# Prompt attention of a hybrid decoder layer: a pair's value products in two parts, output copies one step later

## The chip, the cores and the metric

The kernel runs on one core of a Trainium2 chip, as one program with one launch. The metric is the device time in microseconds; a comparison takes the median of several runs. The engines are named as in the profile: PE is TensorE (PEld its weight loads), DVE is VectorE, ACT is ScalarE, POOL is GpSimd and SP is SyncE, which here only issues DMAs.

## The reference, cut to what matters

The kernel computes one step of a decoder layer for 1024 prompt tokens and 64 sample tokens: a gated feed-forward half step, a mixer of latent attention (8 heads) and a linear recurrence, an output projection, and a second feed-forward half step. The change lies in the attention of the prompt tokens:

```
def block(args):                       # one block of 128 queries
    i, q_i, qr_i = args
    qpos = i * qb + jnp.arange(qb)
    s = _mla_scores(q_i, qr_i, ckv_f, kr_f)
    s = jnp.where((qpos[:, None] >= kpos[None, :])[None, None], s, NEG)
    p = jax.nn.softmax(s, axis=-1)
    return jnp.einsum('bhqk,bkr->bqhr', p, ckv_f)
...
y_mla = jnp.einsum('bshr,rhv->bshv', o_lat, w_uv).reshape(B, S, MLA_HEADS * MLA_V)
```

The kernel multiplies the latent rows by `w_uv` first, so that per head the values are 1024 x 64, and then needs, per head, scores (causal), exponentials, and probabilities times values, with the division by the row sums at the end.

## The kernel before, in words

The program is a row of stages that follow each other on the engines: feed-forward a, input projection, prompt attention (`mla_prompt`), sample attention, the recurrence, output projection, feed-forward b. Each engine has its own list of instructions, written out by hand in the source, and engines wait for each other by semaphores; there is no planner.

In `mla_prompt` the 1024 queries are 8 tiles of 128, and the keys are 8 blocks of 128; tile i sees the blocks 0 to i. For every head h (8) there are 8 steps i. In step i:

- PE issues `scores(h, i + 1)` (L2306) into one of two pairs of PSUM banks (in step 7 those of tile 0 of the next head), then, in steps 0 to 2, one piece of the next head's queries and keys (`piece`, L2288 and L2292), then `turn(h, i)` (L2320): i + 1 transpositions of the probabilities of tile i. The turn waits for the exponentials of tile i and for the copies of the turn before.
- DVE adds the causal mask to the scores of tile i + 1 (L2537), takes the negative maxima (L2539), and copies up to four turned blocks of tile i to PT (L2548).
- ACT copies the other turned blocks (L2463), then takes the exponentials of tile i + 1 (L2434), which also give the row sums.

Two tiles, 2m and 2m + 1, make a pair m. `pv(h, m)` (L2334) multiplies the pair's turned probabilities by the values: the even tile on the left 64 columns of the array, the odd one on the right 64 columns, key block by key block, 4m + 3 products in all, accumulated in bank 6 of PSUM. Each product is two PE instructions in the trace, so the groups show as x6, x14, x22 and x30. `pv(h, m)` stands in step 2m + 2 behind the turn; that of pair 3 stands in step 0 of the next head. ACT copies the pair's result out in the same step, behind the exponentials (`out`, L2472). With pair 3 ACT also sends the row sums to memory (`send_row_sums`, L2479); POOL loads them back spread over the partitions (L2616), multiplies the head's outputs by them (L2620) and stores the head (L2624). In the last head the pieces are replaced by work for the sample tokens (`queries`, `turn_queries`, `latent_queries`, `turn_page_group`).

PT has four slots, so the copies of a tile wait until the products of the pair two back are done (`o_done`).

Of the kernel before, what the change touches and what calls it, by code (L numbers as in the profile page):

```python
# [30 lines left out]
NTP = TP // P  # L31
# [5 lines left out]
H, HD = 8, 64  # L37
# [2159 lines left out]
def mla_prompt(nc, S, blk, lat, A, y_mlaT, rl_dram, inputs, sems, before, late, first):  # L2197

    QD = HD + ROPE
    NQP = NTP // 2  # L2200
    used = first.used
    with ExitStack() as ctx:
# [3 lines left out]
        def sem(name):  # L2206
            return Sem(nc, sems, "mp_" + name, used)
# [15 lines left out]
        t_done, o_done, y_made = sem("t_done"), sem("o_done"), sem("y_made")  # L2223
        pt_act, pt_dve = Later(v_act, NTP // 2), Later(v_dve, NTP // 2)
# [5 lines left out]
        def heads(body):  # L2230

            for h in range(H):
                body(h, h % 2, h + 1 < H)
# [5 lines left out]
        def half(par):  # L2239

            return slice(HD * par, HD * par + HD)
# [5 lines left out]
        def slot(h, i):  # L2247

            return 2 * (i // 2 % 2) + i % 2
# [23 lines left out]
        def _(pe):  # L2273
            def piece(h, u, j):

                if not (known(h, 1) and j == 0):
                    pe.wait_ge(pc_copied.h, pc_copied.at(h * NPC + j))
                if j == 1 or j == 2:
                    pe.wait_ge(roped.h, roped.at(h * 2 + j))
                if j == 0 and h < 2:  # L2280
                    pe.wait_ge(w_in[u].h, w_in[u].at(64))
                elif j == 0:
                    pe.wait_ge(I.consts_in.h, I.consts_in.at(I.CONSTS))
                c = slice((j % 2) * 512, (j % 2) * 512 + 512)
                if j < 2:
                    for a in range(2):
                        w = wq[:, u, a, :] if h < 2 else I.wq[:, a, h, :]
                        last = nc.tensor.matmul(ps[:, 7, :], w, lat[:, a, c], start=(a == 0), stop=(a == 1))  # L2288
                else:
                    w = wk[:, u, :] if h < 2 else I.wk[:, h * HD:(h + 1) * HD]  # L2290
                    for c in range(2):
                        last = nc.tensor.matmul(ps[c * HD:(c + 1) * HD, 7, :], w, lat[:, 2, c * 512:(c + 1) * 512], start=True,  # L2292
                                                stop=True, tile_position=(0, c * HD), skip_group_check=True)
                last.then_inc(pc_done.h, 1)

            def scores(h, u, i):
                G = h * NTP + i
                if i == 0:
                    pe.wait_ge(pc_copied.h, pc_copied.at(h * NPC + NPC))
                    pe.wait_ge(roped.h, roped.at(h * 2 + 2))  # L2300
                if not known(G, 2):
                    pe.wait_ge(p_made.h, p_made.at(G - 1))
                n = (i + 1) * P
                for c in range(0, n, 512):
                    w = min(512, n - c)
                    last = nc.tensor.matmul(ps[:, 2 * (i % 2) + c // 512, :w], qT[:, u, i * P:(i + 1) * P], kT[:, u, c:c + w],  # L2306
                                            start=True, stop=True)
                last.then_inc(s_done.h, 1)

            def turn(h, i):  # L2310
                G = h * NTP + i
                pe.wait_ge(p_made.h, p_made.at(G + 1))
                if not known(G, 1):
                    pe.wait_ge(pt_dve.h, pt_dve.at(G))
                if i == 0 and not known(h, 1):
                    pe.wait_ge(pt_act.h, pt_act.at(h * 4))
                elif i >= 5:
                    pe.wait_ge(pt_act.h, pt_act.at(h * 4 + i - 4))
                for j in range(i + 1):
                    last = nc.tensor.transpose(ps[:, 4 + j // 4, (j % 4) * P:(j % 4 + 1) * P], Pb[:, i % 2, j * P:(j + 1) * P], S.ident[:])  # L2320
                last.then_inc(t_done.h, 1)

            def pv(h, m):

                pe.wait_ge(pt_dve.h, pt_dve.at(h * NTP + 2 * m + 2))
                if m >= 2:
                    pe.wait_ge(pt_act.h, pt_act.at(h * 4 + 2 * m - 2))
                if h >= 1:
                    pe.wait_ge(y_made.h, y_made.at((h - 1) * NQP + m + 1))
                for j in range(2 * m + 2):  # L2330
                    for par in range(2):
                        i = 2 * m + par
                        if j <= i:
                            last = nc.tensor.matmul(ps[half(par), 6, m * P:(m + 1) * P], V[:, j, h * HD:(h + 1) * HD], PT[:, slot(h, i), j, :],  # L2334
                                                    start=(j == 0), stop=(j == i), tile_position=(0, HD * par), skip_group_check=True)
                last.then_inc(o_done.h, 1)

            pe.wait_ge(wv_in.h, wv_in.at(16))
            before.values(pe)
# [15 lines left out]
            def queries():  # L2355
                pe.wait_ge(I.consts_in.h, I.consts_in.at(I.CONSTS))
                for a in range(2):
                    w = I.wq[:, a, :, :QD].rearrange("p (j s) c -> p s j c", s=2)
                    for s in range(2):
                        last = nc.tensor.matmul(ps[TS * s:TS * s + TS, 7, :4 * QD].rearrange("p (j c) -> p j c", c=QD), lat[:, a, TP:T],  # L2360
                                                w[:, s], start=(a == 0), stop=(a == 1), tile_position=(0, TS * s), skip_group_check=True)
                last.then_inc(I.q_done.h, 1)

            def turn_queries():
                pe.wait_ge(I.q_roped.h, I.q_roped.at(1))
                for j in range(4):
                    last = nc.tensor.transpose(ps[:QD, 7, j * P:(j + 1) * P], I.qs[:, j, :], S.ident[:])
                last.then_inc(I.qt_done.h, 1)

            def latent_queries():  # L2370
                pe.wait_ge(I.qn_made.h, I.qn_made.at(1))
                for h in range(H):
                    last = nc.tensor.matmul(ps[:, 0, h * TS:(h + 1) * TS], I.wukT[:, h, :], I.qnT[:, h, :], start=True, stop=True)
                last.then_inc(I.ql_done.h, 1)
# [10 lines left out]
            def body(h, u, has_next):  # L2385

                for i in range(NTP):
                    if i + 1 < NTP:
                        scores(h, u, i + 1)
                    elif has_next:  # L2390
                        scores(h + 1, 1 - u, 0)
                    if has_next and i < NPC:
                        piece(h + 1, 1 - u, i)
                    if not has_next and i == 0:
                        queries()
                    if not has_next and i == 3:
                        turn_queries()
                    if not has_next and i == 7:
                        latent_queries()
                    turn(h, i)  # L2400
                    if not has_next and i == 7:
                        turn_page_group(0)
                    if i >= 2 and i % 2 == 0:
                        pv(h, i // 2 - 1)
                    elif i == 0 and h >= 1:
                        pv(h - 1, NQP - 1)
            heads(body)
            for k in range(1, 4):
                turn_page_group(k)
            pv(H - 1, NQP - 1)  # L2410

        @blk.scalar
        def _(act):
# [77 lines left out]
            def body(h, u, has_next):  # L2491
                for i in range(NTP):
                    if has_next and i < NPC:
                        copy_piece(h + 1, 1 - u, i)
                    if not has_next and i == 7:
                        copy_latent()
                    if i >= 4:
                        pt(h, i)
                    if i + 1 < NTP:
                        exps(h, i + 1)  # L2500
                    elif has_next:
                        exps(h + 1, 0)
                    if i >= 2 and i % 2 == 0:
                        out(h, i // 2 - 1)
                    elif i == 0 and h >= 1:
                        out(h - 1, NQP - 1)
                        send_row_sums(h - 1)
                    if not has_next and i == 0:
                        copy_queries()
                    if not has_next and i == 3:  # L2510
                        copy_nope()
                    if not has_next and i in (4, 5):
                        copy_rope(2 * i - 8)
                        copy_rope(2 * i - 7)
# [1837 lines left out]
```

## Time and profile before

| | before |
|---|---|
| median of 3 runs | 2378.47 us (2376.24 to 2378.83) |
| the profiled execution | 2370.88 us, span 2368.3 us |
| PE busy | 2281.4 us, 96% of the span |
| PEld busy | 2022.1 us, 85% |
| DVE busy | 1563.6 us, 66% |
| ACT busy | 1025.5 us, 43% |
| POOL busy | 457.8 us, 19% |

Busy times are from the profiled execution and are shares of its span. The recorded end of a matmul is modelled, so the time between two groups of matmuls is read from their starts; an idle time that the record names ahead of a group is counted from the modelled end.

### The profile page before, as it was taken

How to read it: one execution, taken by the hardware profiler on the slowest of the kernel's cores; microseconds unless marked ns; L12 is line 12 of the kernel's file. 1: busy time of each engine (PE TensorE's matmuls, PEld its weight loads, DVE VectorE, ACT ScalarE, POOL GpSimd, SP SyncE). 2: the span in 40 equal slices, each digit the busy share in tenths (PEclk: the TensorE clock that was granted, in tenths of full speed). 3: DMA queues.
4: the chain of work that ended last, by engine and by line, in shares of the span. 5: the costliest groups of instructions: out<-in, count | busy, mean ns of one | idle time of the engine just before them, and what ended most of it. 6: DMA issues, size and time to landing. Idle time of an engine off the chain costs nothing.

```text
span 2368.3 us, 52206 instructions
## 1 busy us (share of the span) xinstructions
PE 2281.4 (96%) x21030; PEld 2022.1 (85%) x21030; DVE 1563.6 (66%) x2616; ACT 1025.5 (43%) x1839; POOL 457.8 (19%) x452
## 2 busy tenths in 40 slices
PE   7999999999999999999998999997999999999997
PEld 7999999988888788856567898786999999998886
DVE  6776766665686756766644666747777766675577
ACT  6333333355454747544543353524433333345442
POOL 4222200001025102101110132446223300000105
PEclk9999999999999999999999999998999999999999
DMA  4465532378555444533332122434455533349652
GB/s 165 145 220 193 189 104 84 121 246 279 184 185 184 126 121 110 153 71 81 72 83 106 44 71 72 166 117 153 156 192 186 198 127 112 104 148 329 200 176 108
DMA packets 322577, 348.28 MB, mean 147 GB/s; under 512 B 49921, under 2 KB 220754, under 8 KB 321570
## 3 DMA queue, kind: packets, MB, share of 16 engines
q1 hardware_dynamic: 259650, 286.40, 38.1%
q10 hardware_dynamic: 60576, 53.65, 6.7%
q0 software_dynamic: 2112, 4.89, 0.8%
q8 instruction: 167, 2.74, 0.5%
q14 instruction: 72, 0.59, 0.1%
HBM read 245.91 MB, written 98.44 MB: 145 GB/s over the span
## 4 chain that ended last, share of the span: by engine, by line
PE 79%; DVE 9%; issue 5%; ACT 4%; DMA 1%; POOL 1%; SPq 1%; ACTq 0%; POOLq 0%; DVEq 0%
PE ps_b L763 19%; PE ps_a L763 18%; PE ps_a L470 7%; PE ps_b L470 6%; PE ps_pj L1541 4%; PE ps_rk L3253 4%; PE ps_wo L4075 4%; PE ps_mp L2306 2%; PE ps_pj L1523 2%; PE ps_mp L2334 2%; PE ps_rk L3349 1%; PE ps_mp L2320 1%; PE ps_rk L3263 1%; PE ps_mp L2288 1%; PE ps_rk L3401 1%
## 5 line engine op out<-in xcount | busy, mean ns | idle before, releaser
L763 PE MATMUL ps_b<-X_b,W_b 128*128 128x272 f32 x3696 | 466.7, 289 | 8.9 <-DVE X_b L1036 7.8
L763 PEld LDWEIGHTS ps_b<-X_b,W_b 128*128 128x128 f32 x3696 | 465.2, 189 | 10.3 <-DVE X_b L1036 8.0
L763 PE MATMUL ps_a<-X_a,W_a 128*128 128x272 f32 x3696 | 466.7, 289 | 5.6 <-DVE X_a L1036 2.4
L763 PEld LDWEIGHTS ps_a<-X_a,W_a 128*128 128x128 f32 x3696 | 464.9, 189 | 7.5 <-DVE G_a L1093 3.4
L470 PE MATMUL ps_b<-W_b,H_b 128*128 128x512 f32 x924 | 214.8, 389 | 1.0 <-DVE H_b L1122 1.0
L470 PE MATMUL ps_a<-W_a,H_a 128*128 128x512 f32 x924 | 215.3, 389 | 0.0
L470 PEld LDWEIGHTS ps_b<-W_b,H_b 128*128 128x128 f32 x924 | 173.3, 188 | 37.4 <-DVE W_b L1075 1.4
L470 PEld LDWEIGHTS ps_a<-W_a,H_a 128*128 128x128 f32 x924 | 173.2, 188 | 35.8
L844 ACT ACTIVATE W_b<-wraw_b 128x512 fp32r<-128x512 f32 x154 | 95.8, 629 | 164.2 <-PE ps_b L763 64.3
L844 ACT ACTIVATE W_a<-wraw_a 128x512 fp32r<-128x512 f32 x154 | 95.8, 629 | 164.0 <-PE ps_a L763 64.1
L1075 DVE TENSOR_TENSOR W_b<-wraw_b,W_b 128x512 fp32r<-128x512 f32 x154 | 118.5, 775 | 69.5 <-ACT W_b L844 69.5
L1075 DVE TENSOR_TENSOR W_a<-wraw_a,W_a 128x512 fp32r<-128x512 f32 x154 | 112.5, 736 | 69.5 <-ACT W_a L844 69.5
L1075 DVE TENSOR_TENSOR W_a<-T_a,W_a 128x512 fp32r<-128x512 f32 x88 | 73.2, 832 | 46.4 <-ACT W_a L844 46.3
L1235 POOL TENSOR_TENSOR hraw_a<-hraw_a 128x512 f32<-128x512 f32 x44 | 67.2, 1528 | 183.7 <-DMA hraw_a<-in_ffa_w_down 181.1
L1235 POOL TENSOR_TENSOR hraw_b<-hraw_b 128x512 f32<-128x512 f32 x44 | 67.4, 1531 | 182.4 <-DMA hraw_b<-in_ffb_w_down 179.8
L1075 DVE TENSOR_TENSOR W_b<-T_b,W_b 128x512 fp32r<-128x512 f32 x88 | 71.8, 816 | 45.7 <-ACT W_b L844 45.5
L1541 PE MATMUL ps_pj<-xhi_pj,whi_pj 128*128 128x288 f32 (+1 forms) x336 | 94.1, 334 | 0.0
L844 ACT ACTIVATE G_a<-ps_a 128x544 f32<-128x544 f32 x66 | 41.2, 624 | 121.6 <-PE ps_a L763 121.6
L844 ACT ACTIVATE G_b<-ps_b 128x544 f32<-128x544 f32 x66 | 41.2, 624 | 121.0 <-PE ps_b L763 120.9
L1541 PE MATMUL ps_pj<-xhi_pj,wlo_pj 128*128 128x288 f32 (+1 forms) x336 | 91.6, 327 | 0.0
L844 ACT ACTIVATE W_a<-T_a 128x512 fp32r<-128x512 f32 x88 | 55.3, 628 | 83.8 <-PE ps_a L763 70.4
L1541 PE MATMUL ps_pj<-xlo_pj,whi_pj 128*128 128x288 f32 (+1 forms) x336 | 91.6, 327 | 0.0
(528 smaller groups left out, 4135.7 us busy)
## 6 DMA issues: line engine op xcount, KB each, us to landing
hraw_a<-hidden SPq DMA_DIRECT2D x77, 256.0 KB, 3.6
hraw_b<-hidden SPq DMA_DIRECT2D x77, 256.0 KB, 3.7
wraw_pj<-in_w_in SPq DMA_DIRECT2D x28, 512.0 KB, 3.7
wraw_a<-in_ffa_w_gate SPq DMA_DIRECT2D x22, 512.0 KB, 4.7
wraw_a<-in_ffa_w_up SPq DMA_DIRECT2D x22, 512.0 KB, 4.6
hraw_a<-in_ffa_w_down SPq DMA_DIRECT2D x22, 512.0 KB, 5.6
down_sums<-hraw_a SPq DMA_DIRECT2D x11, 1024.0 KB, 6.4
wraw_a<-down_sums SPq DMA_DIRECT2D x44, 256.0 KB, 2.9
```

The lines of the kernel that those rows point to most:

```text
L470: last = nc.tensor.matmul(ps[:, banks_of(i)[a], :], hidden(s, hp)[:, a * P:(a + 1) * P], W[:, n % WC, wp, :], start=(i != 2 and j == 0 and ...
L763: last = nc.tensor.matmul(ps[:, bank + p, :PIECE], W[:, n % WC, wp, k * P:(k + 1) * P], operand(i, xp)[:, k, p * PIECE:(p + 1) * PIECE], s ...
L844: return nc.scalar.activation(out, src, ACT.Copy)
L1075: V.tensor_tensor(W[:, n % WC, 1, :], source(n), W[:, n % WC, 0, :].bitcast(F32), ALU.subtract).then_inc(Q.w_split.h, 1)
L1235: G_.tensor_tensor(hraw[:, out, :512], hraw[:, a, :512], hraw[:, b, :512], ALU.subtract).then_inc(Q.d_made.h, 1)
L1523: last = nc.tensor.matmul(ps[:r, mla_bank(b, n), :MLA_COLS], x[:, 2 * j + kk, cols], w[:, s % 2, kk * MLA_COLS:(kk + 1) * MLA_COLS], start ...
L1541: last = nc.tensor.matmul(ps[:, bank, :c], w[:, s % 2, k * P:(k + 1) * P], x[:, k, o:o + c], start=(k == 0 and n == 0), stop=(k == KD - 1 ...
L2288: last = nc.tensor.matmul(ps[:, 7, :], w, lat[:, a, c], start=(a == 0), stop=(a == 1))
L2306: last = nc.tensor.matmul(ps[:, 2 * (i % 2) + c // 512, :w], qT[:, u, i * P:(i + 1) * P], kT[:, u, c:c + w], start=True, stop=True)
L2334: last = nc.tensor.matmul(ps[half(par), 6, m * P:(m + 1) * P], V[:, j, h * HD:(h + 1) * HD], PT[:, slot(h, i), j, :], start=(j == 0), stop ...
L3253: return mm(out[pair_rows(k)], lhsT[pair_rows(k)], rhs[pair_rows(k)], start=start, stop=stop, tile_position=(W * k, W * k), skip_group_che ...
L4075: last = nc.tensor.matmul(ps[:, out_bank(t) + c, :], a[:, s, k, :], b[:, k, c * 512:(c + 1) * 512], start=(k == 0 and n == 0), stop=(k == ...
```

## The change

The products of a pair are issued in two parts. Part 0 takes the key blocks 0 to m, part 1 the key blocks m + 1 to 2m + 1. Part 0 stays in step 2m + 2 (for pair 3: step 0 of the next head), part 1 is issued one step later, behind the turn of that step. ACT's copy of the pair, and the send of the row sums with that of pair 3, move one step later too. Part 0 now waits for the output copy of the pair before it (`y_made`), where the whole group waited for the copy of the same pair of the head before; part 1 waits for ACT's copies to PT in pairs 2 and 3. After the last head both parts of the last pair follow each other.

```diff
-            def pv(h, m):
-
-                pe.wait_ge(pt_dve.h, pt_dve.at(h * NTP + 2 * m + 2))
-                if m >= 2:
+            def pv(h, m, part):
+
+                if part == 0:
+                    pe.wait_ge(pt_dve.h, pt_dve.at(h * NTP + 2 * m + 2))
+                if part == 0 and h + m >= 1:
+                    pe.wait_ge(y_made.h, y_made.at(h * NQP + m))
+                if part == 1 and m >= 2:
                     pe.wait_ge(pt_act.h, pt_act.at(h * 4 + 2 * m - 2))
-                if h >= 1:
-                    pe.wait_ge(y_made.h, y_made.at((h - 1) * NQP + m + 1))
-                for j in range(2 * m + 2):
+                for j in range(part * (m + 1), (part + 1) * (m + 1)):
                     for par in range(2):
                         i = 2 * m + par
                         if j <= i:
                             last = nc.tensor.matmul(ps[half(par), 6, m * P:(m + 1) * P], V[:, j, h * HD:(h + 1) * HD], PT[:, slot(h, i), j, :],
                                                     start=(j == 0), stop=(j == i), tile_position=(0, HD * par), skip_group_check=True)
-                last.then_inc(o_done.h, 1)
+                if part == 1:
+                    last.then_inc(o_done.h, 1)
...
-                    if i >= 2 and i % 2 == 0:
-                        pv(h, i // 2 - 1)
-                    elif i == 0 and h >= 1:
-                        pv(h - 1, NQP - 1)
+                    if i >= 2:
+                        pv(h, i // 2 - 1, i % 2)
+                    elif h >= 1:
+                        pv(h - 1, NQP - 1, i)
...
-            pv(H - 1, NQP - 1)
+            for part in range(2):
+                pv(H - 1, NQP - 1, part)
...
-                    if i >= 2 and i % 2 == 0:
+                    if i >= 2 and i % 2 == 1:
                         out(h, i // 2 - 1)
-                    elif i == 0 and h >= 1:
+                    elif i == 1 and h >= 1:
                         out(h - 1, NQP - 1)
                         send_row_sums(h - 1)
```

## Rows read from the trace of the kernel before

**Rows 1.** Windows: start and end, length, busy us (instructions) by engine, clock, DMA.

```profile
1004.00:1191.60 187.60, 181.30 (x1183) 112.26 (x1182) 114.14 (x220) 90.94 (x228) 26.13 (x37) 1.00 0.36 76
```

**Rows 2.** Timeline of PE, one head: start us, us, engine, line, operation, count.

```profile
1074.49 0.27 PE L2320 MATMUL ps_mp<-ident,Pb_mp 128*128 128x128 f32 x1
1074.69 1.97 PE L2334 MATMUL ps_mp<-PT_mp,V_mp 128*64 128x128 f32 x30
...
1081.24 0.55 PE L2320 MATMUL ps_mp<-ident,Pb_mp 128*128 128x128 f32 x3
1081.72 0.66 PE L2334 MATMUL ps_mp<-PT_mp,V_mp 128*64 128x128 f32 x6
1082.31 1.35 PE L2306 MATMUL ps_mp<-kT_mp,qT_mp 128*128 128x512 f32 x4
1083.49 0.60 PE L2320 MATMUL ps_mp<-ident,Pb_mp 128*128 128x128 f32 x4
1083.93 1.46 PE L2306 MATMUL ps_mp<-kT_mp,qT_mp 128*128 128x512 f32 x4
1085.82 0.77 PE L2320 MATMUL ps_mp<-ident,Pb_mp 128*128 128x128 f32 x5 [0.44 <-DVE PT_mp L2548]
1086.52 1.09 PE L2334 MATMUL ps_mp<-PT_mp,V_mp 128*64 128x128 f32 x14
1087.54 1.77 PE L2306 MATMUL ps_mp<-kT_mp,qT_mp 128*128 128x512 f32 x4
1089.15 0.82 PE L2320 MATMUL ps_mp<-ident,Pb_mp 128*128 128x128 f32 x6
1089.81 1.88 PE L2306 MATMUL ps_mp<-kT_mp,qT_mp 128*128 128x512 f32 x4
1091.97 0.98 PE L2320 MATMUL ps_mp<-ident,Pb_mp 128*128 128x128 f32 x7 [0.28 <-ACT Pb_mp L2434]
1092.88 1.53 PE L2334 MATMUL ps_mp<-PT_mp,V_mp 128*64 128x128 f32 x22
1094.34 0.49 PE L2306 MATMUL ps_mp<-kT_mp,qT_mp 128*128 128x128 f32 x2
1094.66 1.06 PE L2320 MATMUL ps_mp<-ident,Pb_mp 128*128 128x128 f32 x8
1095.56 0.60 PE L2306 MATMUL ps_mp<-kT_mp,qT_mp 128*128 128x256 f32 x2
1095.99 1.88 PE L2288 MATMUL ps_mp<-lat,wq_si 128*128 128x512 f32 x4
```

**Rows 3.** Timeline of DVE and ACT, the same head, around tile 7.

```profile
1091.73 0.30 DVE L2537 TENSOR_TENSOR ps_mp<-ps_mp,causal_mp 128x128 f32<-128x128 f32 x1 [0.35 <-PE ps_mp L2306]
...
1092.06 1.22 DVE L2539 TENSOR_REDUCE nm_mp<-ps_mp 128x1 f32<-128x1024 f32 x1
...
1092.98 0.49 ACT L2463 ACTIVATE PT_mp<-ps_mp 128x384 f32<-128x384 f32 x1 [1.07 <-PE ps_mp L2320]
...
1093.37 1.11 ACT L2434 ACTIVATE Pb_mp<-ps_mp,nm_mp 128x1024 f32<-128x1024 f32 x1
...
1094.37 0.20 ACT L2434 ACTIVATION_READ_ACCUMULATOR Pb_mp<-ps_mp,nm_mp 128x1 f32 x1
```

**Rows 4.** Timeline of ACT, the same head, exponentials of tile 3 and output copy.

```profile
1082.58 0.69 ACT L2434 ACTIVATE Pb_mp<-ps_mp,nm_mp 128x512 f32<-128x512 f32 x1
1083.16 0.19 ACT L2434 ACTIVATION_READ_ACCUMULATOR Pb_mp<-ps_mp,nm_mp 128x1 f32 x1
1083.26 0.27 ACT L2472 ACTIVATE yb_mp<-ps_mp 128x128 f32<-128x128 f32 x1
```

**Rows 5.** Timeline of PE in the last head.

```profile
1171.93 0.55 PE L2320 MATMUL ps_mp<-ident,Pb_mp 128*128 128x128 f32 x3 [0.61 <-ACT Pb_mp L2434]
```

**Rows 6.** Timeline: the send of a head's row sums and POOL's product with them.

```profile
1076.76 0.37 ACTq L2479 DMA_DIRECT2D row_sums<-rl_mp  x1
...
1092.41 1.26 POOL L2620 TENSOR_TENSOR yb_mp<-yb_mp,rlb_mp 128x512 f32<-128x512 f32 x1 [4.48 <-DMA rlb_mp<-row_sums]
```

## The prediction, made before the change was run

> **What bounds the kernel now.** I read first the busy time of the stage the change touches, then its order of time on PE, then the same stretch on DVE and ACT, then who waits for the row sums. Prompt attention takes 187.60 us of the span of 2368.3; PE is busy for 181.30 of them and the granted clock is 1.00, the 2.4 GHz level [rows 1]. So PE sets the stage, 6.3 us are idle by the record, and nothing outside the stage is edited: what PE gains or loses here moves the end by as much, because the sample stage's first instructions follow on PE directly.
>
> In the order of time [rows 2] a head is one repeated pattern. In step i PE issues the scores of tile i+1, turns tile i (i+1 transpositions), and in even steps issues a pair's value products. PE waits in two places of a head: ahead of the turn of tile 4 (x5) and of tile 6 (x7). I price them from starts, since the recorded ends of matmuls lag. The scores of tile 5 start at 1083.93 and take six blocks of 0.215 (256 keys took 1095.56 to 1095.99 = 0.43), so PE could go on at 1085.22 and goes on at 1085.82: 0.60 lost. The scores of tile 7 start at 1089.81, eight blocks are 1.72, PE could go on at 1091.53 and goes on at 1091.97: 0.44 lost. After a wait the first transposition is also 0.06 slower (below). **1.15 us a head** are to be had there, and no more. Both waits end with the exponentials of the same tile: scores, mask and maximum on DVE, exponential on ACT, turn.
>
> **What the change moves, and its price.** No product, copy or DMA is added or removed. Of a pair's 2m+2 key blocks, the upper half moves from step 2m+2 to step 2m+3, behind the turn there.
>
> *The change of array shape.* Products use two halves of 64 columns, scores and turns the full array. From starts [rows 2]:
> - Turns followed by scores: x4 0.44, x6 0.66, x8 0.90, so 0.11 each. The single turn ahead of x30 products takes 1074.49 to 1074.69 = 0.20: 0.09 more. (x5 takes 0.70 = 0.55 + 0.09 + 0.06 and x7 0.91 = 0.77 + 0.09 + 0.05; the last terms are the slower start after a wait.)
> - Products: x6 0.59, x14 1.02, x22 1.46 for 2, 4 and 6 key blocks: 0.22 a block, and 0.15 once per group.
> - Scores behind products: 640 keys 1.18 against 5 x 0.215 = 1.075; 896 keys 1.61 against 1.505; 128 keys 0.32 against 0.215: each 0.105 more.
>
> A group of products thus costs 0.09 + 0.15 + 0.105 = **0.345 us beyond its blocks**, whatever its size. Today there are 4 groups a head; the second parts make 4 more (3 in the first head, which has no head before it; the very last part follows its first part directly), 31 in all: 31 x 0.345 = 10.7 us. Both ends: nothing, if a second part, half of which wait for no semaphore, enters without these gaps; 0.345 if it is the change of shape. I take 0.345: the turns and scores also wait for semaphores, and x4, x6 and x8 show no gap between them.
> Two statements of the Trainium skill go opposite ways here. TensorE: Matmul & The Clock Gate (Step-by-step: what each phase is for) says the drain of one matmul overlaps the filling of the next, so that a stream pays only its columns; by that the 31 groups would add nothing and the sum would be that of the first rival below. TensorEngine Tiling (Array Packing) (Tiling Modes) says that a change of tiling mode drains the engine; this case's rows agree with it, by 0.345 a group.
>
> *The two waits.* From the end of tile 4's scores (1083.49) to its turn (1085.82) the chain takes 2.33. Then PE has: a wait at tile 3 (0.13, below), turn of tile 3 0.44 + 0.06 + 0.09, one block 0.22 + 0.15, scores of tile 5 0.105 + 1.29 = 2.48: covered. For tile 6 the chain takes 1089.15 to 1091.97 = 2.82, and PE has 0.66 + 0.09 + 0.44 + 0.15 + 0.105 + 1.72 = 3.17: covered. Tile 5 loses two blocks of cover; its chain lies between these two, some 2.58, and it keeps 0.55 + 0.09 + 0.44 + 0.15 + 0.105 + 1.505 = 2.84. So both waits go: **-1.15 a head**.
>
> *What is late next.* The turn of tile 7 has today just enough in front of it. Its chain from the end of the scores at 1091.53 [rows 2, 3]: mask starts 0.20 later (1091.73), maximum at 1092.06 for 1.22, exponential 0.03 later at the earliest (1093.31; it starts at 1093.37 behind ACT's copy of tile 6), 1.20 until the row sum is read (1093.37 to 1094.57), 0.05 to PE: 3.03. PE now fills it with 0.44 of wait, the turn of tile 6 0.91, x22 1.46 and the next head's first scores 0.32 = 3.13; 0.10 to spare. Then it has the turn 0.77 + 0.09, three blocks 0.66 + 0.15 and 0.32 = 1.99: a new wait of 1.04, with the slower start **+1.10 a head**. The copy of tile 6 on ACT does not hold it up: 0.77 + 0.20 + 0.49 = 1.46 after the scores, earlier than the maximum at 1.75. Behind the waiting turn are its copies and the moved second part.
> The turn of tile 3 starts at 1083.49; its probabilities are complete at 1083.16 + 0.19 = 1083.35 [rows 4], ready for PE at 1083.40. One block of 0.22 leaves its cover: 0.13 + 0.06 = **+0.19**.
>
> *The moved wait for the output copy.* A first part now waits for the copy of the pair before it. That copy stands on ACT right behind the exponential for which the turn ahead of the first part waits: 1083.26 + 0.27 = 1083.53, 0.18 after the probabilities [rows 4]. PE needs 0.05 and at least three transpositions, 0.33, from there (in step 0 a weight piece lies between): free. Were it late, everything behind it on PE would wait; at worst copy and latency, 0.27 + 0.20 a part. I take 0. The wait for the free slot of PT was for the pair two back; its second part now ends a step later, still ahead of the turn whose copy waits for it: no cost.
>
> *Row sums.* Their send (ACT's queue) moves with the copy to step 1, and behind it POOL's two broadcast loads, product and two stores. Send 1076.76, product 1092.41 [rows 6]: 15.7 us. The next send a head later needs only the loads; PE waits for none of it. In the last head the send leaves at the latest two steps in (6.75, as 1074.49 to 1081.24), and 187.60 / 8 - 6.75 = 16.7 us are left: covered; if not, ACT would hold the last copies by the difference. SP's page loads are not passed by anything.
>
> **The sum.**
> - First head: 3 x 0.345 - 1.15 + 1.10 + 0.19 = +1.2.
> - Six heads: 1.38 - 1.15 + 1.10 + 0.19 = +1.52 each, +9.1.
> - Last head: no weight pieces, so another wait, 0.61 by the record ahead of the turn of tile 2 (x3) [rows 5], 0.77 + 0.06 from starts by the same 0.16 of lag; x7 as before. The first gets 0.88 of products and 0.345 in front, the second as above: -0.83 - 0.50. The latent queries stand ahead of tile 7's turn, so no new wait. 4 x 0.345 - 1.33 = +0.05.
>
> Together **+10.3 us**. On the profiled execution, 2370.88 (span 2368.3), that is 2381.2; it ran 7.6 below the median of the runs shown, 2378.47. On that median: **2388.8 us**, 0.43% slower. 0.2% (4.8 us) is about what can be told from no change.
>
> **Rivals.**
> - *The second parts enter and leave without gaps* (same). Then the covers shrink too: ahead of tile 4 0.13 + 0.50 + 0.22 + 1.29 = 2.14 against 2.33 leaves 0.19 + 0.06; tile 6 has 0.66 + 0.44 + 1.72 = 2.82, just covered. A head: -1.15 + 1.10 + 0.19 + 0.25 = +0.39, seven of them +2.7, the last -1.33: +1.4, 2379.9. For it: the second parts of pairs 0 and 1 wait for nothing. Against it: every one of the present groups shows the gaps. The streaming rule named above stands beside this one. It would come under 4.8 us from a third of my price downwards.
> - *The moved products run wholly inside the present waits* (faster). Seven times 1.15 and 1.33 would come back: -9.4, 2369.1. That asks that the moved work with its changes of shape costs nothing new; it decides where what is added in a head (1.38 + 1.10 + 0.19 = 2.67 by the rows) stays under 1.15. For it: DVE and ACT are idle for much of the stage, and the waits do lie behind the moved parts. Against it: the spare time ahead of tile 7 is 0.10 and 0.65 of blocks is taken from it.
> - *The output copy ends late* (slower still). If a first part waited for 0.2 in each of its 31 places: +6, 2395. Against it 0.15 of spare at the tightest place (step 2).
>
> **Chances.** The forecast, slower by some 6 to 14 us: 0.72. Gaps free or nearly: 0.13. Faster: 0.05. Output copy late or the new wait larger: 0.10. The range goes from the first rival to near the last: 2380 to 2394, with 2385 to 2392 for the likeliest alone. Faster by over 0.2%: 0.05; within: 0.13; slower: 0.82.
>
> **What would show it.** Right: x5 and x7 turns without idle time; x8 turns with 0.9 idle by the record, released by ACT's exponential, in seven heads; the product groups of 8, 12 and 16 instructions each with 0.15 over 0.22 a block; scores after second parts 0.105 longer; the stage up from 187.6 to some 198 us. Wrong: a second part directly 0.11 behind its turn; an x8 turn without a wait; idle time ahead of products, released by ACT's output copy.

## The result, and the profile after

The changed kernel took 2386.41 us, the median of 8 runs, against 2377.48 for 8 runs of the kernel before beside it: a ratio of 1.0043, with a 95% interval of 1.0031 to 1.0054. That is slower by some 9 us (7 to 13 by the interval), where +10.3 was predicted, from a base 1 us higher.

The profiled execution took 2385.13 us (span 2382.6, granted clock 0.99 as before). From the first scores of prompt attention to the first transposition of the sample stage it took 197.9 us, against 188.0 before: +9.9. The span is longer by 14.3. Of the rest 2.5 lie ahead of the first scores, where no line was edited, and 1.9 behind the stage. The eight runs of the kernel before alone lie 7.6 apart, so only the stage is explained here.

The windows view of the stage between these two starts, before and after, with the columns of [rows 1], whose window is 0.4 shorter:

```profile
1003.63:1191.62 187.99, 181.69 (x1185) 112.64 (x1185) 114.14 (x220) 90.94 (x228) 26.13 (x37) 1.00 0.36 76
1006.14:1204.05 197.91, 191.35 (x1185) 114.32 (x1185) 114.52 (x220) 92.54 (x228) 26.08 (x37) 1.00 0.33 73
```

PE's busy time grew by 9.7, with as many instructions and the same clock. The recorded busy time holds the gaps between instructions of one stretch, so this alone does not say whether PE works or pauses. The order of time does. One head of the timeline of PE after, which answers to [rows 2]:

```profile
1076.99 1.09 PE L2320 MATMUL ps_mp<-ident,Pb_mp 128*128 128x128 f32 x8 [0.90 <-ACT Pb_mp L2437]
1078.01 0.88 PE L2335 MATMUL ps_mp<-PT_mp,V_mp 128*64 128x128 f32 x10
1078.81 0.70 PE L2306 MATMUL ps_mp<-kT_mp,qT_mp 128*128 128x256 f32 x2
1079.35 1.88 PE L2288 MATMUL ps_mp<-lat,wq_si 128*128 128x512 f32 x4
1081.07 0.27 PE L2320 MATMUL ps_mp<-ident,Pb_mp 128*128 128x128 f32 x1
1081.27 1.09 PE L2335 MATMUL ps_mp<-PT_mp,V_mp 128*64 128x128 f32 x16
1082.29 0.91 PE L2306 MATMUL ps_mp<-kT_mp,qT_mp 128*128 128x384 f32 x2
...
1089.01 1.35 PE L2306 MATMUL ps_mp<-kT_mp,qT_mp 128*128 128x512 f32 x4
1090.33 0.66 PE L2320 MATMUL ps_mp<-ident,Pb_mp 128*128 128x128 f32 x4
1090.92 0.43 PE L2335 MATMUL ps_mp<-PT_mp,V_mp 128*64 128x128 f32 x2
1091.28 1.56 PE L2306 MATMUL ps_mp<-kT_mp,qT_mp 128*128 128x512 f32 x4
1092.67 0.71 PE L2320 MATMUL ps_mp<-ident,Pb_mp 128*128 128x128 f32 x5
1093.31 0.66 PE L2335 MATMUL ps_mp<-PT_mp,V_mp 128*64 128x128 f32 x8
1093.90 1.77 PE L2306 MATMUL ps_mp<-kT_mp,qT_mp 128*128 128x512 f32 x4
1095.51 0.82 PE L2320 MATMUL ps_mp<-ident,Pb_mp 128*128 128x128 f32 x6
1096.26 0.66 PE L2335 MATMUL ps_mp<-PT_mp,V_mp 128*64 128x128 f32 x6
1096.84 1.98 PE L2306 MATMUL ps_mp<-kT_mp,qT_mp 128*128 128x512 f32 x4
1098.66 0.93 PE L2320 MATMUL ps_mp<-ident,Pb_mp 128*128 128x128 f32 x7
1099.52 0.88 PE L2335 MATMUL ps_mp<-PT_mp,V_mp 128*64 128x128 f32 x12
1100.33 0.49 PE L2306 MATMUL ps_mp<-kT_mp,qT_mp 128*128 128x128 f32 x2
1101.72 1.09 PE L2320 MATMUL ps_mp<-ident,Pb_mp 128*128 128x128 f32 x8 [0.90 <-ACT Pb_mp L2437]
```

- Every turn is now followed by products, and every one shows the 0.09 ahead of them: x6 0.75 and x7 0.86 from start to start, against 0.66 and 0.77 without.
- Every group of products has its constant: x16 takes 1082.29 - 1081.27 = 1.02 and x8 0.59, four and two key blocks of 0.22 with 0.15 over.
- The turns x5 and x7 no longer wait; x8 does. The scores ahead of it start at 1100.33 and take 0.32; PE could go on at 1100.65 and goes on at 1101.72: 1.07.
- The scores ahead of the turn x4 (tile 3) start at 1089.01 and take 1.18; the turn starts 0.14 later than that, and its first transposition is 0.06 slower: 0.20 where 0.19 was worked out.
- From x8 to x8 a head takes 24.73, against 23.21 from one such start to the next before.

The waits view of PE, in the prompt stage of the kernel after (who waits, for whom, us in total, times, longest):

```profile
PE ps_mp L2320 <- ACT Pb_mp L2437: 6.3, 7, 0.9
```

and of the kernel before:

```profile
PE ps_mp L2320 <- ACT Pb_mp L2434: 5.0, 14, 0.6
PE ps_mp L2320 <- DVE PT_mp L2548: 0.9, 2, 0.4
```

Sixteen waits of at most 0.6 became seven of 0.9, one in each head but the last: the chain of tile 7. ACT's timeline shows its end, and answers to [rows 3]:

```profile
1099.63 0.49 ACT L2466 ACTIVATE PT_mp<-ps_mp 128x384 f32<-128x384 f32 x1 [1.19 <-PE ps_mp L2320]
1100.46 1.11 ACT L2437 ACTIVATE Pb_mp<-ps_mp,nm_mp 128x1024 f32<-128x1024 f32 x1 [0.34 <-DVE nm_mp L2542]
1101.47 0.19 ACT L2437 ACTIVATION_READ_ACCUMULATOR Pb_mp<-ps_mp,nm_mp 128x1 f32 x1
```

The copy of tile 6 ends 0.34 before the exponential starts, which waits for DVE's maximum: it holds nothing up. The row sums after, against [rows 6], leave the send 15.2 us before POOL's product, and no instruction of PE waits for them:

```profile
1086.26 0.37 ACTq L2482 DMA_DIRECT2D row_sums<-rl_mp  x1
...
1101.47 1.26 POOL L2623 TENSOR_TENSOR yb_mp<-yb_mp,rlb_mp 128x512 f32<-128x512 f32 x1 [3.61 <-DMA rlb_mp<-row_sums]
```

### The profile page after: what moved, and what is told of

Same layout as the page of the kernel before. It is cut to its first block, busy times and chain, and to the rows that moved or that the text cites. A ratio compares the mean times of both kernels' runs of the same rounds, so it can differ in the third digit from the quotient of the medians.

```text
span 2382.6 us, 52207 instructions
## 1 busy us (share of the span) xinstructions
PE 2295.7 (96%) x21030; PEld 2027.4 (85%) x21030; DVE 1563.5 (66%) x2616; ACT 1026.7 (43%) x1839; POOL 457.6 (19%) x452
## 4 chain that ended last, share of the span: by engine, by line
PE 82%; DVE 8%; issue 4%; ACT 3%; POOL 1%; DMA 1%; SPq 0%; ACTq 0%; POOLq 0%; DVEq 0%
PE ps_b L763 19%; PE ps_a L763 18%; PE ps_a L470 7%; PE ps_b L470 6%; PE ps_pj L1541 5%; PE ps_rk L3256 4%; PE ps_wo L4078 4%; PE ps_mp L2306 3%; PE ps_pj L1523 2%; PE ps_mp L2335 2%; PE ps_mp L2320 1%; PE ps_rk L3352 1%; PE ps_mp L2288 1%; PE ps_rk L3266 1%; PE ps_rk L3404 1%
## 5 line engine op out<-in xcount | busy, mean ns | idle before, releaser
L844 ACT ACTIVATE W_b<-T_b 128x512 fp32r<-128x512 f32 x88 | 55.3, 628 | 84.0 <-PE ps_b L763 69.0
```

The costliest lines, as they stand in the source:

```text
L844: return nc.scalar.activation(out, src, ACT.Copy)
```

## The experiments

Twelve kernels. "Prompt stage" runs from the first scores to the first transposition of the sample stage (188.0 us before, 197.9 after); "sample stage" is the attention of the sample group behind it, from the first to the last start of its PE work (74.2 before, 73.8 after). Its cached keys lie in 128 pages; for each page SP reads the page's number and issues two loads, one of latent rows (`ck_si`) and one of rotary keys (`kr_si`). Stages come from one profiled execution each, ratios from all runs.

**The later copies alone.** This is the kernel before, its products whole, with only the copies and the send one step later:

```diff
-                if h >= 1:
-                    pe.wait_ge(y_made.h, y_made.at((h - 1) * NQP + m + 1))
+                if h + m >= 1:
+                    pe.wait_ge(y_made.h, y_made.at(h * NQP + m))
...
-                    if i >= 2 and i % 2 == 0:
+                    if i >= 2 and i % 2 == 1:
                         out(h, i // 2 - 1)
-                    elif i == 0 and h >= 1:
+                    elif i == 1 and h >= 1:
```

> Products whole as before; only the output copies and the send of the row sums move one step later, and the products wait for the copy of the pair before them. Theory (the price is the added groups with their changes of array shape, and cover lost ahead of tile 7's turn): no change, stage 188.0 us within 0.5, waits of 0.44 and 0.28 where they were. Rival A (the moved copies, their wait and the later row sums cost): 8 to 10 us slower, idle time ahead of products or of the first sample work. Rival B (cover lost alone, the added groups are free): no change.

Measured: 1.0021 (1.0009 to 1.0034). The prompt stage is 188.1, as before, and its PE waits for no copy; but the time is longer by half of what the whole change costs. Its sample stage took 78.7, 4.4 more, and has a wait that before and after lack:

```profile
PE ps_ms L2782 <- DMA kr_si<-in_cache_krT: 3.1, 1, 3.1
```

So the two parts of the change do not simply add up, and work far from the edit reacts. I come back to it.

**One shape.** Products over the full array, once whole and once split, so that no product group changes PE's shape (the pieces over 64 columns, L2292, still do). The kernels leave out the products of the even tile of a pair; those of the odd tile take 128 columns of V. In both:

```diff
-                    for par in range(2):
-                        i = 2 * m + par
-                        if j <= i:
-                            last = nc.tensor.matmul(ps[half(par), 6, m * P:(m + 1) * P], V[:, j, h * HD:(h + 1) * HD], PT[:, slot(h, i), j, :],
-                                                    start=(j == 0), stop=(j == i), tile_position=(0, HD * par), skip_group_check=True)
+                    i, v0 = 2 * m + 1, min(h * HD, RW - P)
+                    last = nc.tensor.matmul(ps[:, 6, m * P:(m + 1) * P], V[:, j, v0:v0 + P], PT[:, slot(h, i), j, :],
+                                            start=(j == 0), stop=(j == i), skip_group_check=True)
```

> Leaves out part of the computation: only the odd tile of a pair is multiplied, with the values of two heads as 128 columns, so that a product fills the whole array and takes the time of a pair of halves; no change of shape is left between turns, products and scores. Whole groups, as before. Theory: the 4 changes a head go (1.38), part of it comes back as waits, since the cover shrinks: some 1.25 a head, 9 to 10 us faster than before. Rival B (groups are free, only cover matters): no change.

> As full_whole (the same part left out), but each group in two parts as in the change. Theory: against full_whole only the moved cover is left: 0.76 a head by the same sums with no price of shape, 4 us slower than full_whole; turns 0.11 a transposition right up to the products. Rival B: the whole difference of the change, 9 to 10 us, between full_whole and full_split.

Measured: whole 1.0007 (0.9995 to 1.0018), prompt stage 180.0; split 1.0019 (1.0006 to 1.0033), prompt stage 183.3. PE's timeline with whole products in one shape:

```profile
1077.70 0.27 PE L2320 MATMUL ps_mp<-ident,Pb_mp 128*128 128x128 f32 x1
1077.81 1.95 PE L2332 MATMUL ps_mp<-PT_mp,V_mp 128*128 128x128 f32 x16
1079.60 0.81 PE L2306 MATMUL ps_mp<-kT_mp,qT_mp 128*128 128x384 f32 x2
...
1082.18 1.02 PE L2306 MATMUL ps_mp<-kT_mp,qT_mp 128*128 128x512 f32 x2
1083.13 1.08 PE L2292 MATMUL ps_mp<-lat,wk_si 128*64 128x512 f32 x4
...
1089.88 1.67 PE L2306 MATMUL ps_mp<-kT_mp,qT_mp 128*128 128x512 f32 x4
1091.38 0.82 PE L2320 MATMUL ps_mp<-ident,Pb_mp 128*128 128x128 f32 x6
```

The products follow their turn by 0.11, eight blocks take 1.79 (8 x 0.22 is 1.76), and the scores of 896 keys behind products take 1.50, seven blocks of 0.215: the three gaps are gone. In the same kernel the piece over 64 columns keeps its gap: the scores ahead of it take 0.95 where four blocks are 0.86. A group here has about half as many instructions as before; but in two shapes the constant was the same from x6 to x22 [rows 2], so it doesn't go by their number.

In one shape the split costs the stage 3.3 us, in two shapes 9.9; by that two thirds of the cost come with the change of shape, not as an exact share, since the waits differ too. What is left are waits: the split in one shape has those at tiles 3 and 7, longer, as its cover lacks the gaps:

```profile
1087.88 0.66 PE L2320 MATMUL ps_mp<-ident,Pb_mp 128*128 128x128 f32 x4 [0.32 <-ACT Pb_mp L2435]
...
1098.39 1.09 PE L2320 MATMUL ps_mp<-ident,Pb_mp 128*128 128x128 f32 x8 [1.23 <-ACT Pb_mp L2435]
```

The time did not follow the stage: 8 us shorter, and no faster. The sample stage of the whole one took 84.5, with 9.2 of wait for a load, that of the split one 79.6 with 4.1.

**The last cover back.** This is the changed kernel with pair 2 whole in step 6, ahead of tile 7's turn:

```diff
-                    if i >= 2:
+                    if i in (6, 7):
+                        if i == 6:
+                            pv(h, 2, 0)
+                            pv(h, 2, 1)
+                    elif i >= 2:
                         pv(h, i // 2 - 1, i % 2)
```

> The change, but pair 2 keeps both parts in step 6. Theory: 3 added groups a head (+1.04), the two old waits gone (-1.15), tile 3 +0.19, ahead of tile 7 a wait of 0.38 + 0.06 in place of 1.10: +0.52 a head, some 3 us slower than before in all; recorded idle ahead of the x8 turns about 0.25. Rival B (groups free): -0.5 a head, 4 us faster than before.

Measured: 1.0030 (1.0018 to 1.0042); prompt stage 190.6. Tile 7's waits fall from 0.9 to 0.2 each:

```profile
PE ps_mp L2320 <- ACT Pb_mp L2441: 1.7, 7, 0.2
```

The stage is 7.3 shorter than after: 0.345 of gaps in eight heads and 0.66 of wait in seven are saved by the prices, 7.4 together. It is 2.6 longer than before, near the +3 that the prices give, and far from the -4 that the free-gaps rival gives. The time is longer by 7 us all the same: the sample stage took 77.5, 3.3 more than before, and waits 2.7 for a load.

**Only that pair split.** The counterpart, pairs 0, 1 and 3 whole:

```diff
-                    if i >= 2:
-                        pv(h, i // 2 - 1, i % 2)
-                    elif h >= 1:
-                        pv(h - 1, NQP - 1, i)
+                    if i >= 6:
+                        pv(h, 2, i % 2)
+                    elif i % 2 == 0 and i >= 2:
+                        pv(h, i // 2 - 1, 0)
+                        pv(h, i // 2 - 1, 1)
+                    elif i == 0 and h >= 1:
+                        pv(h - 1, NQP - 1, 0)
+                        pv(h - 1, NQP - 1, 1)
```

> Only pair 2 is in two parts (its second part in step 7); the parts of the other pairs follow each other directly, output copies one step later. Theory: one added group (+0.35 a head); ahead of tile 7 the three moved blocks and nothing else are missing, 3.03 against 0.44 + 1.99 + 0.05: a wait of 0.55 + 0.06; the waits at tiles 4 and 6 stay as before: +0.95 a head, some 6.5 to 7 us slower than before. Rival B (groups free): 0.6 a head, 4 us slower.

Measured: 1.0028 (1.0015 to 1.0040); prompt stage 195.8, +7.9, more than either theory gave. All three waits are there, from one head:

```profile
1097.96 0.77 PE L2320 MATMUL ps_mp<-ident,Pb_mp 128*128 128x128 f32 x5 [0.44 <-ACT Pb_mp L2441]
...
1104.11 0.98 PE L2320 MATMUL ps_mp<-ident,Pb_mp 128*128 128x128 f32 x7 [0.28 <-ACT Pb_mp L2441]
1106.77 1.09 PE L2320 MATMUL ps_mp<-ident,Pb_mp 128*128 128x128 f32 x8 [0.45 <-ACT Pb_mp L2441]
```

The x8 turn waits 0.45 in each of seven heads, half of what it does after: the wait at x7 is back and covers part of the same chain. A head takes 24.21 from one x1 turn to the next, 1.00 more than before, where 0.95 was worked out. The rest is in two heads, whose x7 turns wait 0.49 and 0.82 in place of 0.28, and in the last one. So the wait at tile 7 comes with the split of pair 2, and the waits at tiles 4 and 6 go with the splits of the others.

**Products ahead of the turn** ("ahead"). If the waits at tiles 4 and 6 are to be filled, a whole group can be put in front of the turn: no more changes of shape, and one wait less. The kernel before with

```diff
+                    if i in (2, 4):
+                        pv(h, i // 2 - 1)
+                    elif i == 0 and h >= 1:
+                        pv(h - 1, NQP - 1)
...
                     turn(h, i)
...
-                    if i >= 2 and i % 2 == 0:
-                        pv(h, i // 2 - 1)
-                    elif i == 0 and h >= 1:
-                        pv(h - 1, NQP - 1)
+                    if i == 6:
+                        pv(h, 2)
```

and the wait for the copy as in the first experiment; the copies stay.

> A way to use the wait at tile 4 without an added group: products whole, but those of pairs 0, 1 and 3 stand between the scores and the turn of their step instead of behind the turn; pair 2 stays behind its turn, copies stay. Theory: pair 1's products run while the exponential of tile 4 is made, so the wait of 0.60 falls to some 0.1; the scores follow a turn instead of products, 0.105 less each, and the turn behind products costs 0.06 more; tile 3 gets a wait of some 0.25; tile 6 stays at 0.44: -0.7 a head, 5 to 6 us faster than before. Rival (the turn, now later, holds up the copies to PT and with them the next tile): no gain, new idle time ahead of tiles 3 and 5.

Measured: 1.0000 (0.9984 to 1.0015). The stage did as forecast: 181.7, and a head takes 1095.71 - 1073.27 = 22.44 from x8 to x8. The sample stage took 82.8 and gave it all back. Its waits on PE:

```profile
PE ps_ms L2784 <- DMA kr_si<-in_cache_krT: 8.0, 1, 8.0
PE ps_ms L2784 <- ACT ckT_ms L2898: 2.3, 5, 1.1
```

The load waited for is one of the 128 of rotary keys, each issued behind the load of its page's latent rows. SP issues them by itself from early in the prompt stage on. SP's timeline shows the pitch, one page in 1.62 us:

```profile
1240.41 0.32 SPq L2715 DMA_DIRECT2D kr_si<-in_cache_krT  x1
1241.49 0.36 SPq L2713 DMA_DIRECT2D ck_si<-in_cache_ckv  x1
1242.03 0.32 SPq L2715 DMA_DIRECT2D kr_si<-in_cache_krT  x1
```

The instructions on the rotary keys as one group (duration ns min/median/max, first and last start), in the kernels "ahead", before and after:

```profile
L2715 SPq DMA_DIRECT2D kr_si<-in_cache_krT x128: 89/336/3589, 1019.7 to 1242.0; - x128
```

```profile
L2713 SPq DMA_DIRECT2D kr_si<-in_cache_krT x128: 312/336/1088, 1015.7 to 1233.7; - x128
```

```profile
L2716 SPq DMA_DIRECT2D kr_si<-in_cache_krT x128: 3/336/1337, 1018.2 to 1242.2; - x128
```

From the first to the last the 128 pages take 218 to 224 us in these three, and up to 226 in the other kernels with these loads ("pair 2 whole"), whatever prompt attention does. In "ahead" the last PE work of the sample stage starts at 1272.3, 30.3 after the last load; in the four others whose sample stage waits for a page load this is 30.3 to 31.2. In the kernel before it is 1265.9, 32.2 after; after the change 35.6. So the kernel before stands within some 2 us of a floor set by SP's issue in its profiled execution, which had the shortest of these issue times and was 7.6 below the median; its margin in others is not known. What a prompt stage gains below the floor is lost behind it.

**Off SP's queue.** To lift the floor, the rotary keys' loads of one sample were moved to POOL's queue, at the head of each body of POOL's loop, with a semaphore of their own that the sample scores wait for:

```diff
-            sp.dma_start(self.kr[rows, b, cols], self.A["cache_krT"][ds(page, 1)].rearrange("a p t -> p (a t)")).then_inc(
-                self.pg_in[b // 2].h, 16)
...
+            page = pool.value_load(self.pages[0:1, b * NPG + j:b * NPG + j + 1], min_val=0, max_val=n_phys - 1)
+            pool.dma_start(self.kr[rows, b, cols], self.A["cache_krT"][ds(page, 1)].rearrange("a p t -> p (a t)")).then_inc(
+                self.kr_in.h, 16)
...
+                I.load_rotary(pool, h)
```

in four kernels: before, after, later copies, and "ahead".

> The kernel before, with the 128 loads of the sample tokens' rotary key pages moved from SP's queue to POOL's, 16 ahead of each head's row sums. Theory of the floor: SP issues a page's two loads every 1.63 us, its last one 230 to 238 us after the first scores, and the sample stage ends some 31 us behind that, whatever prompt attention takes; the kernel before stands at this floor in most executions. With half the loads gone from SP the floor goes: the sample stage takes 74 us behind the prompt stage (188.0), no wait for a page load in it, total the same or up to 5 us faster. Rival (no floor): the same time as before and no difference in which runs wait.

> The changed kernel with the rotary pages on POOL's queue. Theory: the whole stage difference shows, some 10 us slower than the kernel before with the same loads; prompt stage 197.9. Rival (the change also costs by its later copies): 14 us.

> Whole products with output copies and row sums one step later, rotary pages on POOL's queue. Theory of the floor: the 0.2% that the late copies cost was in the page loads, so now it equals the kernel before with the same loads within 2 us. Rival (later copies or row sums cost by themselves): 5 us slower than that kernel.

> Products of pairs 0, 1 and 3 ahead of the turn of their step, rotary pages on POOL's queue. Theory of the floor: the 6.3 us that the stage gained and the sample stage gave back now reach the end: 6 us faster than the kernel before with the same loads, 6 to 10 us (0.25 to 0.4%) faster than the kernel before. Rival (the gain is lost elsewhere): no faster than the kernel before with the same loads.

Measured, against the kernel before: 1.0085 (1.0070 to 1.0101), 1.0116 (1.0098 to 1.0134), 1.0108 (1.0092 to 1.0125) and 1.0089 (1.0072 to 1.0106). All are slower, and the expectations missed. POOL takes 1.14 us a load, and the products and stores of the heads queue behind: in the first of them the last store is issued 223.0 us after the first scores, against 203.1 before, and the sample stage waits for it:

```profile
ACT PT_ms L2908 <- DMA y_mlaT<-yb_mp: 10.0, 1, 10.0
```

All four have this wait, of 9.7 to 11.1, and their prompt stages take 193.9 to 198.4, longer than with the loads on SP. One floor was replaced by another, so they say nothing clear about the first. Between themselves, the later copies are again slower, by 6 us in the medians (2406.29 against 2399.85), where the theory of the floor asked for the same time and its rival for 5; their last store leaves 226.6 after the first scores, not 223.0. The changed kernel is slower by 6, where 10 was expected.

**Fewer loads.** Instead SP's loads were cut: rotary keys from consecutive pages, four loads a sample in place of 16. Their paging is left out.

```diff
-            sp.dma_start(self.kr[rows, b, cols], self.A["cache_krT"][ds(page, 1)].rearrange("a p t -> p (a t)")).then_inc(
-                self.pg_in[b // 2].h, 16)
+            if j % 4 == 3:
+                g = j // 4
+                sp.dma_start(self.kr[ROPE * g:ROPE * (g + 1), b, :].rearrange("p (a t) -> p a t", t=P),
+                             self.A["cache_krT"][b * NPG + 4 * g:b * NPG + 4 * g + 4].rearrange("a p t -> p a t")).then_inc(
+                    self.pg_in[b // 2].h, 16)
```

> Whole products with output copies and row sums one step later. Leaves out the paging of the sample tokens' rotary keys: they are read from consecutive pages, four loads a sample in place of 16, so SP issues 20 loads a sample and not 32, and nothing moves to POOL. Theory of the floor: prompt stage 188.1, sample stage 73 to 75 with no wait for a page load, total equal to the kernel before or up to 5 us faster. Rival (later copies or row sums cost by themselves): 5 us slower than before, as late_copies was.

> Products of pairs 0, 1 and 3 ahead of the turn of their step, with the same part left out (rotary keys from consecutive pages, 20 loads a sample). Theory of the floor: prompt stage 181.7, sample stage 73 to 75, no wait for a page load; 6 us faster than late_few and 6 to 11 us (0.25 to 0.45%) faster than the kernel before. Rival (the stage's gain is lost elsewhere): no faster than before, the sample stage or a later one longer by 6.

Measured: later copies 1.0016 (1.0005 to 1.0027), "ahead" 0.9982 (0.9970 to 0.9995). In neither does PE wait for a page load in the sample stage. "Ahead", which was even with the kernel before while it waited 8.0 for a page, is now faster than it, though by less than expected; and 8.9 us faster than later copies with the same loads. That the page loads hid part of a shorter prompt stage is what the traces show, by the wait that is gone. The times alone do not: the kernel before was not timed with fewer loads, so what these save by themselves is not separated, and the intervals of "ahead" with all loads and with fewer overlap.

Later copies stay slower than before without any wait for a page, where they were expected equal or faster. Of their prompt stage 1.2 is one x7 turn that waits 1.5. Their sample stage waits longer for the prompt's last store than before's (3.6 against 1.7), which leaves 206.2 after the first scores, against 203.1:

```profile
ACT PT_ms L2898 <- DMA y_mlaT<-yb_mp: 3.6, 1, 3.6
```

"Ahead" with the same loads has 2.8 of it, so this does not explain the 8.9 between them.

**The two stages together.** In us, with the sum of both against the 262.2 of the kernel before (0.1% is 2.4 us):

| kernel | prompt stage | sample stage | both, against before | measured ratio |
|---|---|---|---|---|
| after | 197.9 | 73.8 | +9.5 | 1.0043 |
| later copies | 188.1 | 78.7 | +4.5 | 1.0021 |
| one shape, whole | 180.0 | 84.5 | +2.3 | 1.0007 |
| one shape, split | 183.3 | 79.6 | +0.6 | 1.0019 |
| pair 2 whole | 190.6 | 77.5 | +5.8 | 1.0030 |
| only pair 2 split | 195.8 | 73.8 | +7.4 | 1.0028 |
| ahead | 181.7 | 82.8 | +2.3 | 1.0000 |
| POOL's queue: before | 194.8 | 89.9 | +22.6 | 1.0085 |
| POOL's queue: after | 198.4 | 88.6 | +24.8 | 1.0116 |
| POOL's queue: later copies | 197.0 | 91.2 | +26.1 | 1.0108 |
| POOL's queue: ahead | 193.9 | 89.0 | +20.6 | 1.0089 |
| fewer loads: later copies | 189.3 | 76.1 | +3.2 | 1.0016 |
| fewer loads: ahead | 184.0 | 76.9 | -1.4 | 0.9982 |

The sum of both stages, from one execution each, comes within 4 us of every measured difference; the prompt stage alone does not.

## Why the prediction was right, step by step

**The price of a group: right, and shown.** 0.09 ahead, 0.15 in the group, 0.105 on the scores behind: the added groups have each where they were put. That it is the change of shape, and not the semaphores, was argued in the prediction; the two kernels in one shape have the same semaphores and show it. The first rival falls with it. The Trainium skill's statement that a stream pays only its columns (TensorE: Matmul & The Clock Gate, Step-by-step: what each phase is for) thus agrees with this case within one shape, with 0.11 a transposition, 0.22 a block and next to nothing between. Between two shapes the Trainium skill's other statement, that a change of tiling mode drains the engine (TensorEngine Tiling (Array Packing), Tiling Modes), agrees, with 0.345 a group; that the drain is what takes this time no row shows.

**The waits: right.** x5 and x7 wait no more, x8 waits 1.07 where 1.04 was worked out, x4 costs 0.20 where 0.19 was. The kernels that give back or take only pair 2's cover move the wait at x8 and leave the others as the prices have them. The rival that the moved products fill the present waits asked for under 1.15 of added work a head; a head grew by 24.73 - 23.21 = 1.52, the sum predicted, although waits of 1.15 went, so 2.67 was added.

**The sum by parts**, from the starts of the x1 turns: first head +1.18 (predicted +1.2), six heads +9.12 (+9.1), last head -0.22 (+0.05). In the last head a wait of 0.17 ahead of x5 was overlooked, which goes as well. From the first scores to the first such turn there are -0.16, ahead of the change. Together +9.9 against +10.3.

**The copies: right where it was looked for, open as a whole.** No first part waits for a copy, and with later copies alone the prompt stage takes 188.1, as before. But later copies alone are slower in all three settings: by 0.21% as they are, by 0.16% with fewer loads (against the kernel before with all of them), by 6 us with the loads on POOL (against the kernel before with the same). The term that the prediction puts at 0 is not borne out. In the profile with fewer loads 3.2 us are found against the kernel before, 1.3 in the prompt stage, nearly all in one head, and 1.9 in the sample stage, as much as the longer wait for the last store; as they are, 3.1 are a wait for a page load. Why the copies bring these is not settled, and single executions of unchanged code differ by as much. The whole change has the later copies too, and is longer by the stage's 9.9 and not by that and 4 more. Its sample stage begins 9.8 later after the first scores than that of later copies alone and has no wait for a page load; that the one takes away the other is likely, and was not separated.

**What was not foreseen.** The prediction held that what PE gains or loses in the stage moves the end by as much. That held for the change, and for pair 2 alone split, whose sample stages took 73.8; it failed wherever the sample stage met the page loads, with pair 2 whole (stage +2.6, time +7) as with "ahead" (stage -6.3, time even). "SP's page loads are not passed by anything" is true of the queue's order, and missed that they set a floor. For a forecast of +10 in the stage this did no harm, but that was not worked out, so the close agreement of the total owes something to luck. Had the forecast been the faster rival, -9.4, it would have failed: the kernel "ahead" made the stage 6.3 shorter and gained nothing.

No kernel that does the whole computation was measured faster than the kernel before.

## What to carry to other kernels

Before cutting a group of matmuls to fill a wait, count the changes of array shape that the cut adds, and price one from starts next to each other; here one costs more than half of the longest wait to be filled. Then ask which work covers the next chain: the blocks that fill one wait are the cover of another. A stage on the bound engine's path gains only down to the next floor, so look for the queue that feeds the stage behind it and how long after its last load that stage ends.

## What the runs showed of the hardware

- A group of matmuls over two halves of 64 columns, between instructions over the full array, cost 0.345 us beyond its blocks: 0.09 ahead, 0.15 in it, 0.105 behind. The 0.15 is the same, within 0.01, for groups of 2 to 22 instructions, and all three are gone where the products take the full array.
- SP reads a page's number and issues its two loads in 1.62 us. 128 pages take 218 to 226 us, although such a load lands 1.8 us after its issue (median, the kernel before). On POOL, reading a number and issuing one load takes 1.14 us.
